# Loading all nine parts of the expert weight ring during the mix, and the gathers' constants alone behind the gathers

**Profiler page.** One profiled execution on the slowest core, in us unless ns is written; L12 is line 12 of the kernel. 1 busy time (PEld: TensorE's weight loads), 2 busy tenths in 40 slices (PEclk: granted clock), 3 DMA queues, 4 the chain that ended last, 5 costly groups with the idle time before them and its releaser, 6 DMA issues. The chain is left out here.

```text
span 1193.2 us, 32800 instructions
## 1 busy us (share of the span) xinstructions
PE 1128.0 (95%) x14032; PEld 879.7 (74%) x14032; DVE 703.6 (59%) x1530; ACT 452.8 (38%) x941; POOL 363.2 (30%) x418
## 2 busy tenths in 40 slices
PE   5799999999999999999997999999999999999996
PEld 1699988888878888788885678778766655665663
DVE  1765553334187888864466766766655665565564
ACT  3942111121265666642221243433444324333433
POOL 0000000000220000010004456766666676655533
PEclk9899999999999999999998999999999999999998
DMA  9739854444377677545365999999999999999991
GB/s 375 286 138 316 298 185 148 146 146 136 119 243 235 166 175 177 116 148 199 119 228 225 401 417 414 414 415 413 415 414 414 416 415 415 415 415 417 413 371 69
DMA packets 86358, 339.66 MB, mean 285 GB/s; under 512 B 19247, under 2 KB 52807, under 8 KB 70531
## 3 DMA queue, kind: packets, MB, share of 16 engines
q1 hardware_dynamic: 61267, 302.01, 66.4%
q0 software_dynamic: 13248, 21.08, 4.9%
q10 hardware_dynamic: 11696, 14.46, 4.2%
HBM read 315.41 MB, written 35.16 MB: 294 GB/s over the span
## 5 line engine op out<-in xcount | busy, mean ns | idle before, releaser
L2480 PE MATMUL p_layers<-ahead,xt 128*32 128x256 f32 x2112 | 117.8, 380 | 6.7 <-DMA ahead<-in_w_gate_up 4.9
L2236 POOL DMA_INDIRECT out<-x,arena x81 | 80.6, 995 | 108.0 <-DVE x L2401 89.3
L2480 PE MATMUL p_layers<-slot,xt 128*32 128x256 f32 x1920 | 107.3, 380 | 3.7 <-DMA slot<-in_w_gate_up 3.4
L2480 PEld LDWEIGHTS p_layers<-ahead,xt 128*32 128x32 f32 x2112 | 80.0, 110 | 40.1 <-issue 5.6
L1919 POOL DMA_INDIRECT x<-x_rows,arena x81 | 85.5, 1056 | 57.4 <-DMA out<-x,arena 27.4
L2139 PE MATMUL p_a<-tokens_high,half_high 128*128 128x512 f32 (+1 forms) x272 | 101.8, 374 | 0.2 <-DVE half_low L715 0.2
L2140 PE MATMUL p_a<-tokens_low,half_high 128*128 128x512 f32 (+1 forms) x272 | 100.9, 371 | 0.0
L2141 PE MATMUL p_a<-tokens_high,half_low 128*128 128x512 f32 (+1 forms) x272 | 100.8, 371 | 0.0
L2336 DVE SCALAR_TENSOR_TENSOR arena<-x,arena 128x256 f32<-128x256 f32 x81 | 34.7, 481 | 107.0 <-DMA x<-x_rows,arena 106.3
L2480 PEld LDWEIGHTS p_layers<-slot,xt 128*32 128x32 f32 x1920 | 72.9, 110 | 33.2 <-issue 3.3
L2285 ACT ACTIVATE arena<-x 128x256 f32<-128x256 f32 x81 | 33.7, 417 | 140.9 <-DVE x L2386 139.5
(11 more groups left out here) (416 smaller groups left out, 2679.8 us busy)
## 6 DMA issues: line engine op xcount, KB each, us to landing
slot<-in_w_gate_up SPq DMA_DIRECT2D x20, 2048.0 KB, 43.5
ahead<-in_w_gate_up SPq DMA_DIRECT2D x20, 2048.0 KB, 45.5
raw<-in_w_ada SPq DMA_DIRECT2D x24, 1024.0 KB, 7.7
slot<-in_w_down SPq DMA_DIRECT2D x12, 2048.0 KB, 45.1
x<-in_w_gate_up SPq DMA_DIRECT2D x11, 2048.0 KB, 42.5
raw<-in_w_down SPq DMA_DIRECT2D x10, 2048.0 KB
raw<-in_w_gate_up SPq DMA_DIRECT2D x10, 2048.0 KB, 44.1
arena<-in_w_down SPq DMA_DIRECT2D x10, 2048.0 KB
```

Of the source, the lines that this page charges most:

```text
L2236: pool.indirect_dma_start(out_slices, bass.IndirectOffsetOnAxis(ap=s.token[:, b, e:e + 1], axis=0), row_of(n, b), None, bounds_check=GROUP ...
L2480: last = pe.matmul(first_sums[quad(g), b, :], x.xt[n % 2][:, k, b, :], weights[:, r, 2 * g * ES:2 * (g + 1) * ES], start=(k == 0), stop=(k ...
```

**Old kernel.**

| what | before |
|---|---|
| median of 3 runs | 1194.61 us |
| the profiled execution's own time | 1195.02 us |
| its span | 1193.2 us |
| TensorE busy | 1128.0 us (95%) |
| DMA, mean over the span | 285 GB/s |
| first gather issued by GpSimd | 643.97 us |
| first matmul of expert 0 | 648.98 us |
| first matmul of expert 1 | 660.78 us |

**Reference program.**

```python
y = jnp.concatenate([rmsnorm(f_out, g), rmsnorm(na_out, g)], axis=-1) @ w_out[i]
x = x + gt1 * y
h2 = modulate(rmsnorm(x, g_norm2[i]), sh2, sc2)
...
lg = h2 @ w_rg                      # 4 groups, top 1
le = (h2 @ w_re)                    # 8 experts in the group, top 2
...
def expert_block(args):
    xb, e = args
    return (jax.nn.silu(xb @ w_gate[e]) * (xb @ w_up[e])) @ w_down[e]
...
x = rmsnorm(x + gt2 * moe, g_final)
```

**Patch.** Part 6 joins parts 4 and 5 behind `mixed`. Parts 7 and 8 are loaded in halves: 7's first half into chunk 0 once the last latent tile's load may go, 8's second half into chunk 3 once `fout` has been split, 7's second half into chunk 1 once the residual is added, 8's first half into chunk 2 once the logits are there. The experts' stage begins its loads with part 9, which waits for `used`. A wait for parts in slots 7 and 8 counts two transfers for the first turn.

```diff
@@ -57,7 +57,7 @@
 CHUNKS, CHUNK = 6, 2048
 RING = 4
 SLOTS = 9
-AHEAD_SLOT, FIRST_SLOT, LAST_EARLY = 2, 4, 6
+AHEAD_SLOT, FIRST_SLOT, RAW_SLOT = 2, 4, 7
 FIRST_BLOCKS = 2
 WHALVES = 3
 MIX_ORDER = [2, 3, 4, 5, 6, 7, 0, 1]
@@ -1432,12 +1432,14 @@
                     if i >= 2:
                         sp.wait_ge(x_in[i % 2], 16 * (i // 2 + 1))
                     latents(i)
+                load_half(sp, a, s.raw[0], s.loaded[RAW_SLOT], RAW_SLOT, 0)
                 sp.dma_start(a.out, a.x_perm).then_inc(s.out_in, 16)
                 for b in range(2):
                     sp.wait_ge(h_out[b], 16 * EARLY // 2)
                 sp.wait_ge(routed, EARLY)
                 load_part(sp, a, s.x_slot, s.loaded[0], 0)
                 sp.wait_ge(split_low, 3 * NT - 2)
+                load_half(sp, a, s.raw[3], s.loaded[RAW_SLOT + 1], RAW_SLOT + 1, 1)
                 load_part(sp, a, s.late_all, s.loaded[1], 1)
                 for j, dst in ((1, s.scale2_slices), (2, s.shift2_slices)):
                     load_slices(sp, dst, a.vec_rows[j:j + 1, :], s.first_in)
@@ -1446,8 +1448,12 @@
                     for w in range(2):
                         load_half(sp, a, s.ahead[:, w, c * CHUNK:(c + 1) * CHUNK], s.loaded[AHEAD_SLOT + w], AHEAD_SLOT + w, c)
                 sp.wait_ge(mixed, NT + 1)
-                for i in range(FIRST_SLOT, LAST_EARLY):
+                for i in range(FIRST_SLOT, RAW_SLOT):
                     load_part(sp, a, s.last_slots[i - FIRST_SLOT], s.loaded[i], i)
+                sp.wait_ge(added, 2 * NT + 1)
+                load_half(sp, a, s.raw[1], s.loaded[RAW_SLOT], RAW_SLOT, 1)
+                sp.wait_ge(logits, NT + 1)
+                load_half(sp, a, s.raw[2], s.loaded[RAW_SLOT + 1], RAW_SLOT + 1, 0)
 
             @block.gpsimd
             def _(pool):
@@ -1949,7 +1955,7 @@
 
 def parts_in(i):
 
-    return 16 * (i // SLOTS + (2 if i % SLOTS in (AHEAD_SLOT, AHEAD_SLOT + 1) else 1))
+    return 16 * (i // SLOTS + (2 if i % SLOTS in (AHEAD_SLOT, AHEAD_SLOT + 1, RAW_SLOT, RAW_SLOT + 1) else 1))
 
 
 def list_rows(dve, c, digits, rowf, wrap, x):
@@ -2201,9 +2207,8 @@
             load_slices(sp, x.gate2_slices, a.vec_rows[3:4, :], c_in)
             load_slices(sp, s.gain_slices, a.g_final, c_in)
             sp.dma_start(s.quads, a.quads).then_inc(c_in, 16)
-            for i in range(LAST_EARLY, len(order)):
-                if i >= SLOTS:
-                    sp.wait_ge(used, i - SLOTS + 1)
+            for i in range(SLOTS, len(order)):
+                sp.wait_ge(used, i - SLOTS + 1)
                 load_part(sp, a, x.slots[i % SLOTS], loaded[i % SLOTS], i)
             sp.wait_ge(used, len(order))
             spare.sync(sp)
@@ -2769,7 +2774,7 @@
             s.f_first = [early.sb(n, [P, KD - HP, P], F32R) for n in ("f_high", "f_low")]
             s.nt_high = early.sb("nt_high", [P, KD, P], F32R)
         s.ahead = m.sb("ahead", [P, 2, 2 * CHUNK])
-        s.last_slots = [m.sb(f"slot{i}", [P, 2 * CHUNK])[:] for i in range(FIRST_SLOT, FIRST_SLOT + 3)]
+        s.last_slots = [m.sb(f"slot{i}", [P, 2 * CHUNK])[:] for i in range(FIRST_SLOT, RAW_SLOT)]
         part = lambda first, n: s.arena[:, first * 512:(first + n) * 512]
         s.late_raw, s.late_all, s.silu5, s.h5, s.keep = [part(4, 4), part(8, 4)], part(4, 8), part(16, 1), part(17, 1), part(18, 2)
         s.x_slot, s.x_late = flat[:, 0:2 * CHUNK], flat[:, 4 * GROUPS * REC:8 * GROUPS * REC]
```

**Effect.** The edit hardly moved the run time (+0.31%).

The changed kernel takes 1197.91 us (median of 6 runs, 1197.07 to 1199.70) against 1194.42 us before (6 runs): 1.0031 times, 95% interval 1.0020 to 1.0042. It is slower by 3.5 us where 13 us less was forecast.

What follows compares the result with a forecast made beforehand. The prediction took the experts to be bound by the stream of weights: 17 us gained, less 2 to 4 us for first gathers and about 2 us for gaps, left 11 to 13 us, 13 likeliest: 1181.5 us, range 1174 to 1189.

Steps and rivals of the forecast that it cites:

- 17 us: Experts' weight stream: moving parts 6, 7 and 8 ahead of the restart was to bring 17 us together, before costs.
- 15.2 us, taken from the stream that sets the end: Weight stream beside the experts: loading parts 6, 7 and 8 (3 x 2.1 MB at 415 GB/s) earlier shortens it by 15.2 us.
- a reserve: Late experts' stage: TensorE had more idle time than the change would give, 7.1 of 100 us, so 13 us was likeliest.
- 2 to 4 us on the first gathers beside weights: Start of the experts: first gathers, now beside weights, need 2 to 4 us more, starting expert 0 that much later.
- 1.9 us ahead of it: Restart of weight loads: part 9 issued at about 654.4 us, 1.9 us before part 6 was issued in the kernel before.
- 2 us of small gaps in the stream: Start of the weight ring: part 9 onward issued one at a time at TensorE's pace, costing about 2 us at first.
- The side that I named: First gathers and last row stores wait behind all queued weights; expert 0 over 17 us later, about 1200 us; slower: 0.06.

**Why the prediction was wrong.**

**The main cause.** The change takes three weight parts out of the stream beside the experts, and it makes the first expert start later. The first should have brought 17 us and brought 3.7 us, because transfers of token rows held the experts at nearly the same pace as the weights had; the second cost 6.2 us. The changed kernel's profiled execution was also 0.9 us late at the first gather, 0.8 us of it before the first moved load was issued; this is not explained. Together 0.9 + 6.2 - 3.7 = 3.4 us, against 3.25 us between the two profiled executions and 3.5 us between the medians.

**The step that failed: "15.2 us, taken from the stream that sets the end".** The stream did get shorter: at 1150 to 1170 us the DMA engines moved 210 and 72 GB/s where they had moved 359 and 190. But it set the end only together with a second limit close behind it. Every expert also needs nine transfers of token rows, issued by GpSimd beside the ring of weights: three gathers of its rows, three of the running sum that it adds to, three scatters of the result. Before, TensorE's late waits were for weights, and from 790 to 1190 us 70% of the chain that ended last were loads of weights. With weights three parts ahead, these waits went and 19.6 us of others came, at the layer that needs token rows, and 57% of the chain were gathers and scatters. Three experts took VectorE 52.5 us in both kernels (from its first operation on an expert's rows at 923.71 us to that at 976.18 us before, 931.06 to 983.58 us changed), where TensorE without a wait needs 3 x 15.6 = 46.8 us. Two runs show that token rows are the limit. With only the first 2.1 MB loaded early, the experts after the first took 518.2 us, as good as the 518.0 us with all 6.3 MB: more lead bought nothing. And with the gathers of the running sum left out, the same change shortened that stretch by 14.6 us instead of 3.7 (three experts then took 46.8 us), although its start was still late, and the kernel ended 7.6 us ahead of the unchanged one with the same cut.

**What I took for a reserve was none.** I argued that TensorE had more idle time late than the change would need. The idle time was there, 7.1 us in 100, but the releaser that the profile names beside a wait is only the last of several things waited for. It says nothing on how soon the next one came. VectorE had waited 102.0 us for gathered rows in the kernel before; that wait was there to be read, and I did not count it.

**The late start: right in kind, too small by a half.** I put 2 to 4 us on the first gathers beside weights, from a gather of 3.80 us. That row is a gather for expert 1, beside 82 to 175 GB/s; the one that came to matter is expert 0's first. From the issue of the first gather to VectorE's first use of its rows it was 652.05 - 644.82 = 7.2 us, before 647.22 - 643.97 = 3.3 us: 4.0 us more. Unforeseen were 2.2 us more. While it waited TensorE stood idle for 4.96 us, and its granted clock fell from 0.97 at 648 to 650 us to 0.50 at 652 to 658 us, the lower of its two levels (1.2 and 2.4 GHz), where before it was 1.00 from 646 us on: expert 0's first part took 661.25 - 653.85 = 7.4 us instead of 5.2 us. So the ring went on with part 9 at 661.49 us, 5.2 us after the time at which part 6 had been issued before, and not 1.9 us ahead of it. The other cost, 2 us of small gaps in the stream, came about as forecast: the DMA share was 0.84 and 0.94 in the two windows from 660 to 680 us, where it had been 1.01 and 0.99. With the 4.2 MB of part 6 and two halves put back behind the first gathers, expert 1 began 16.8 us after the first gather, exactly as before, and the kernel took 1192.39 us, 0.9979 times the kernel before (0.9967 to 0.9991).

**The side that I named was the right one, by another sum.** I wrote that the time ends on the other side if expert 0 starts over 17 us later. It started 4.9 us later, which was enough, as there were only 3.7 us of gain to lose.

**What stays open.** That transfers of token rows hold the experts is shown, and the chain shows the loop: a gather of some 20 us, VectorE's work on the rows, a scatter of some 20 us that frees a buffer for rows, and then the next gather. How much of each 20 us comes from sharing the full DMA engines with the weights is not shown, so neither is whether less sharing or another order of waits would help more. Gathering one expert further ahead only moved the wait from the x rows to the running sum and brought 3.7 us, which fits both. The Trainium skill, in "DMA: Bandwidth & Descriptors", section "Queues, rings and completion order", says that each DMA engine goes round between the queues that have work, a packet at a time. By that, small transfers slow down beside a full queue however far its data are ahead. The traces agree in kind: a gather took 3.8 us beside lightly loaded engines, 7.1 us beside the loads of the mix and some 20 us beside the ring. No run here changed the sharing itself.

**What to carry to other kernels.**

Before crediting a stage with the bytes or the time taken off its limit, find the second limit: take the engine that feeds the waiting one, and read what that one waits for. A lead in one stream is worth only the distance to the next stream; here 2.1 MB used it up, and 4.2 MB more bought nothing. Filling a pause of the DMA engines is free only if no small transfer that others wait for runs in the pause: here the first gathers did, and their delay came back with a slower clock on top.

**What was not expected of the hardware.**

A gather whose rows VectorE used 3.3 us after its issue on nearly idle DMA engines took 7.2 us beside the mix's last loads, and 16 to 21 us from the last of three gathers issued to their use beside a full ring of 2 MB loads, the same for four experts in a row whether the weights were late (905 to 976 us of the kernel before) or three parts ahead (912 to 984 us of the changed one). Without the gathers of the running sum the full stream ran at 418 instead of 415 GB/s.
